# An MLP row norm applied after its first product instead of before it

**Profiler page.** How to read it: one execution, slowest core, us unless ns; L and a number is a source line. 1 busy time by engine, 2 the same in 40 slices (tenths; PEclk the granted TensorE clock), 3 DMA queues, 4 the chain that set the end, 5 groups by cost and what they waited for, 6 DMA issues and landing times. The chain is left out here.

```text
span 740.4 us, 11722 instructions; the slowest of 8 cores (733.1 to 740.4 us)
## 1 busy us (share of the span) xinstructions
PE 693.8 (94%) x4712; PEld 650.7 (88%) x4712; DVE 503.1 (68%) x672; ACT 387.3 (52%) x585; POOL 104.7 (14%) x106
## 2 busy tenths in 40 slices
PE   3999889999999999999999999999999679699996
PEld 2999789999999999999999999999988557578884
DVE  3874796657656765765575576567577777589884
ACT  4653564544454454445345444534556755477772
POOL 1222121042014004101400420140020000000000
PEclk9999999999999999999999999999999798899999
DMA  8532421014002301400230140023049999999940
GB/s 247 193 116 64 151 71 58 31 38 135 29 1 80 121 1 42 131 30 1 77 124 1 38 135 29 2 77 96 6 167 289 335 327 339 322 296 337 341 168 29
DMA packets 23846, 93.91 MB, mean 127 GB/s; under 512 B 4576, under 2 KB 7648, under 8 KB 18160
## 3 DMA queue, kind: packets, MB, share of 16 engines
q1 hardware_dynamic: 23792, 93.17, 38.7%
HBM read 88.37 MB, written 0.52 MB: 120 GB/s over the span
## 5 line engine op out<-in xcount | busy, mean ns | idle before, releaser
L439 PE MATMUL banks<-w_lo,hn_hi 128*128 128x256 f32 (+1 forms) x576 | 163.9, 284 | 0.6 <-DVE w_lo L818 0.5
L441 PE MATMUL banks<-w_hi,hn_hi 128*128 128x256 f32 (+1 forms) x576 | 162.3, 282 | 0.0
L440 PE MATMUL banks<-w_hi,hn_lo 128*128 128x256 f32 (+1 forms) x576 | 162.1, 281 | 0.0
L425 PE MATMUL banks<-hn_hi,w_lo 128*128 128x344 f32 (+1 forms) x384 | 125.7, 327 | 1.2 <-DVE w_lo L818 1.2
L426 PE MATMUL banks<-hn_lo,w_hi 128*128 128x344 f32 (+1 forms) x384 | 123.3, 321 | 0.0
L427 PE MATMUL banks<-hn_hi,w_hi 128*128 128x344 f32 (+1 forms) x384 | 122.8, 320 | 0.0
L1342 DVE TENSOR_TENSOR f_lo<-wide_slots,f_hi 128x2048 fp32r<-128x2048 f32 x44 | 100.5, 2291 | 21.0 <-ACT f_hi L1284 20.5
L439 PEld LDWEIGHTS banks<-w_lo,hn_hi 128*128 128x128 f32 (+1 forms) x576 | 102.5, 178 | 2.6 <-issue 0.9
L440 PEld LDWEIGHTS banks<-w_hi,hn_lo 128*128 128x128 f32 (+1 forms) x576 | 102.6, 178 | 1.7
L441 PEld LDWEIGHTS banks<-w_hi,hn_hi 128*128 128x128 f32 (+1 forms) x576 | 102.6, 178 | 1.5
L1284 ACT ACTIVATE f_hi<-wide_slots 128x2048 fp32r<-128x2048 f32 x44 | 84.0, 1911 | 25.0 <-PE banks L1267 19.1
(11 more groups left out here) (164 smaller groups left out, 1345.6 us busy)
## 6 DMA issues: line engine op xcount, KB each, us to landing
wide_slots<-in_w_rows SPq DMA_DIRECT2D x44, 1024.0 KB, 12.7
w_raw<-in_w_units SPq DMA_DIRECT2D x58, 512.0 KB, 5.1
rope<-rope SPq DMA_DIRECT2D x64, 43.0 KB, 1.9
att<-in_x SPq DMA_DIRECT2D x4, 512.0 KB, 12.8
rope<-in_w_units SPq DMA_DIRECT2D x3, 512.0 KB, 5.3
mask<-in_w_units SPq DMA_DIRECT2D x3, 512.0 KB, 4.6
rope<-rope SPq DMA_DIRECT2D x32, 44.0 KB, 1.9
outs<-in_x SPq DMA_DIRECT2D x2, 512.0 KB, 14.4
```

The lines of the kernel that those rows point to most:

```text
L425: pe.matmul(out, lo(slot, k, P), x_hi, start=(k == 0), stop=False)
L439: pe.matmul(out, x_hi, lo(slot, k % 4, 2 * P), start=(k == 0), stop=False)
L440: pe.matmul(out, x_lo, hi(slot, k % 4, 2 * P), start=False, stop=False)
L441: mm = pe.matmul(out, x_hi, hi(slot, k % 4, 2 * P), start=False, stop=(k == KT - 1))
```

**Starting point.**

- time, median of 3 runs: 740.88 us (740.63 to 751.15)
- time of the profiled execution: 742.21 us
- its span, slowest core (cores 733.1 to 740.4): 740.4 us
- TensorE matmuls busy: 693.8 us (94%)
- VectorE busy: 503.1 us (68%)
- ScalarE busy: 387.3 us (52%)
- high part of a weight slot, ScalarE, line 1284: 44 times, mean 1911 ns
- low part of a weight slot, VectorE, line 1342: 44 times, mean 2291 ns
- moved by DMA: 93.91 MB, mean 127 GB/s

**Computes.**

```python
def rmsnorm(x, g):
    y = x * lax.rsqrt(jnp.mean(x * x, axis=-1, keepdims=True) + EPS)
    return y * g

ua = oa @ w_out_a                                # 1024 x 1024
ub = ob @ w_out_b                                # 1024 x 1024
merged = sigmoid(ga) * ua + sigmoid(gb) * ub
h = h + merged @ w_out                           # 1024 x 1024
hm = rmsnorm(h, norm_mlp_g)
h = h + square(relu(hm @ w_up)) @ w_down         # 1024 x 4096, 4096 x 1024
return rmsnorm(h, norm_final_g)
```

**Change tried.** The turned rows are now residual times gain, without the inverse root mean square. `relu` is scaled by the inverse mean square instead, and the product of the unscaled positive part with it gives the square. Each half of the rows is added, multiplied by the gain and turned by itself. The steps from the second half of `w_out_a` on have another order: a "front" does the first two tiles of a half, the half proper then the other two; `w_up` runs one product further ahead of `w_down`. The low parts of five slots are placed by a table of their own. The slots in memory follow the new order.

```diff
--- before.py
+++ after.py
@@ -1138,13 +1138,15 @@
         return [("turn", x, g, 0)]
 
     steps = turn_of("ob", 0) + turn_of("ob", 1) + halves("ub", 0) + turn_of("oa", 0) + turn_of("oa", 1) + halves("ub", 1) + halves("ua", 0)
-    steps += [("half", "ua", 1, 0)] + turn_of("m", 0) + [("half", "ua", 1, 1), ("half", "wo", 0, 0), ("half", "wo", 1, 0)] + turn_of("m", 1)
-    steps += [("half", "wo", 0, 1), ("half", "wo", 1, 1)] + turn_of("hm", 0) + turn_of("hm", 1) + halves("up", 0)
-    steps += [("half", "up", 1, 0)] + turn_of("r", 0) + [("half", "up", 1, 1)]
+    steps += [("half", "ua", 1, 0)] + turn_of("m", 0) + [("half", "ua", 1, 1), ("half", "wo", 0, 0)] + turn_of("m", 1)
+    steps += [("half", "wo", 1, 0), ("half", "wo", 0, 1), ("front", "wo", 1, 1)] + turn_of("hm", 0) + [("half", "wo", 1, 1)]
+    steps += [("front", "up", 0, 0)] + turn_of("hm", 1) + [("half", "up", 0, 0), ("half", "up", 1, 0), ("half", "up", 0, 1), ("half", "up", 1, 1)]
+    steps += [("half", "up", 2, 0)] + turn_of("r", 0) + [("half", "up", 2, 1)]
     for f in range(1, FC):
-        steps += halves("up", f) if f > 1 else []
+        steps += halves("up", f + 1) if 1 < f < FC - 1 else []
         steps += [("half", "dn", f - 1, 0)] + turn_of("r", f) + [("half", "dn", f - 1, 1)]
     steps += halves("dn", FC - 1)
+    fronts = {t[1:] for t in steps if t[0] == "front"}
     turn_no = {t[1:3]: n for n, t in enumerate([t for t in steps if t[0] == "turn"])}
     using = [t[1:] for t in steps if t[0] == "half"]
     slot_of = {t: n for n, t in enumerate(using)}
@@ -1184,11 +1186,16 @@
             first = at
             while steps[first][0] == "turn":
                 first -= 1
+            if steps[first][0] == "front":
+                return []
             return [slot_of[steps[first][1:]] + RING2]
         for x, g, i in using:
             last = x != "dn" and i == 1
             count += not last
             slot_used.append((done, product_no[x, g] + 1) if last else (w_used, count))
+
+        wo = slot_of["wo", 0, 0] + RING2
+        LOW_SPLITS = {("wo", 1, 0): (), ("wo", 0, 1): (wo + 1,), ("wo", 1, 1): (wo + 2,), ("up", 0, 0): (wo + 3, wo + 4)}
 
         def high_part(n):
             return w_hi[:, n % RING2, :]
@@ -1219,7 +1226,7 @@
                     load_w(n)
                 for half in range(2):
                     c = slice(half * BANK, (half + 1) * BANK)
-                    sp.wait_ge(normed, half + 2)
+                    sp.wait_ge(normed, half + 3)
                     sp.dma_start(out[:, c], y[:, c]).then_inc(stored, 16)
                 sp.wait_ge(stored, 32)
 
@@ -1234,7 +1241,7 @@
                     elif x == "m":
                         pe.wait_ge(merged_done, g + 1)
                     elif x == "hm":
-                        pe.wait_ge(normed, 1)
+                        pe.wait_ge(normed, g + 1)
                     elif x == "r":
                         pe.wait_ge(emptied, product_no["up", g] + 1)
                     src = r[:, g % 2, :] if x == "r" else source[x][:, g * BANK:(g + 1) * BANK]
@@ -1242,7 +1249,7 @@
                         mm = pe.transpose(ps[:, T_BANKS[no % 2], i * P:(i + 1) * P], src[:, i * P:(i + 1) * P], ident[:, :])
                     mm.then_inc(turned, 1)
 
-                def half(x, g, i):
+                def half(x, g, i, tiles4):
                     slot = slot_of[x, g, i]
                     ring = slot % RING2
                     if x == "dn":
@@ -1254,24 +1261,27 @@
                         first, last = i == 0, i == 1
                         if first and product_no[x, g] >= 4:
                             pe.wait_ge(emptied, product_no[x, g] - 3)
-                    if g == 0 or x == "dn":
+                    if g == 0 or x == "dn" or rows == "hm":
                         pe.wait_ge(lo_done, turn_no[rows, tiles] + 1)
                     if slot == slot_of["dn", 0, 0]:
                         pe.wait_ge(squared, 1)
                     pe.wait_ge(*split_done(slot))
                     x_hi, x_lo = turned_rows(rows, tiles, 0), turned_rows(rows, tiles, 1)
-                    for k in range(4):
+                    for k in tiles4:
                         kc, wc = slice(k * P, (k + 1) * P), slice(k * BANK, (k + 1) * BANK)
                         pe.matmul(bank, x_hi[:, kc], w_lo[:, ring, wc], start=(first and k == 0), stop=False)
                         pe.matmul(bank, x_lo[:, kc], w_hi[:, ring, wc], start=False, stop=False)
                         mm = pe.matmul(bank, x_hi[:, kc], w_hi[:, ring, wc], start=False, stop=(last and k == 3))
-                    mm.then_inc(slot_used[slot][0], 1)
+                    if tiles4[-1] == 3:
+                        mm.then_inc(slot_used[slot][0], 1)
 
                 for kind, x, g, i in steps:
                     if kind == "turn":
                         turn(x, g)
+                    elif kind == "front":
+                        half(x, g, i, (0, 1))
                     else:
-                        half(x, g, i)
+                        half(x, g, i, (2, 3) if (x, g, i) in fronts else (0, 1, 2, 3))
 
             @block.scalar
             def _(act):
@@ -1303,6 +1313,8 @@
                     if n:
                         act.wait_ge(emptied, len(product_no))
                     act.activation(junk, x_rows[:, :], ACT.Square, accum_out=ssum[:, n:n + 1]).then_inc(squared, 1)
+
+                def row_root(n):
                     act.wait_ge(meaned, n + 1)
                     act.activation(rstd[:, n:n + 1], ssum[:, n:n + 1], ACT.Sqrt).then_inc(rooted, 1)
 
@@ -1311,7 +1323,9 @@
                     act.wait_ge(done, no + 1)
                     if f >= 2:
                         act.wait_ge(emptied, no - 1)
-                    act.activation(relu[:, f % 2, :], ps[:, no % 4, :], ACT.Relu).then_inc(relued, 1)
+                    if f == 0:
+                        act.wait_ge(inverted, 1)
+                    act.activation(relu[:, f % 2, :], ps[:, no % 4, :], ACT.Relu, scale=rstd[:, 0:1]).then_inc(relued, 1)
 
                 for g in range(2):
                     high("ob", g)
@@ -1321,17 +1335,20 @@
                 for n in range(2, RING2):
                     split(n)
                 for at, (kind, x, g, i) in enumerate(steps):
+                    if kind == "front":
+                        continue
                     if x == "ob":
                         continue
                     if kind == "turn":
-                        if x == "hm" and g == 0:
+                        high(x, g)
+                        if x == "hm" and g == 1:
                             row_norm(0)
-                        high(x, g)
                     elif x == "up" and i == 1:
                         rectify(g)
                     for n in splits_behind(at):
                         split(n)
                 row_norm(1)
+                row_root(1)
 
             @block.vector
             def _(dve):
@@ -1368,6 +1385,9 @@
                         dve.tensor_tensor(x_rows[:, c], bank, x_rows[:, c], ALU.add).then_inc(emptied, 1)
                         dve.wait_ge(emptied, no + 1)
                         dve.sem_inc(added, 1)
+                        if g == 0:
+                            dve.wait_ge(gains_loaded, 32)
+                        dve.tensor_tensor(y[:, c], x_rows[:, c], gain[:, c], ALU.mult).then_inc(normed, 1)
                     else:
                         dve.wait_ge(relued, g + 1)
                         if g >= 2:
@@ -1375,12 +1395,12 @@
                         dve.scalar_tensor_tensor(out=r[:, g % 2, :], in0=bank, scalar=0.0, in1=relu[:, g % 2, :],
                                                  op0=ALU.max, op1=ALU.mult).then_inc(emptied, 1)
 
-                def row_rstd(n):
+                def row_mean(n):
                     dve.wait_ge(squared, n + 1)
                     dve.tensor_scalar(ssum[:, n:n + 1], ssum[:, n:n + 1], 1.0 / D, EPS, ALU.mult, ALU.add).then_inc(meaned, 1)
-                    dve.wait_ge(rooted, n + 1)
-                    dve.reciprocal(rstd[:, n:n + 1], rstd[:, n:n + 1]).then_inc(inverted, 1)
-                    dve.wait_ge(inverted, n + 1)
+
+                def row_inverse(n, of):
+                    dve.reciprocal(rstd[:, n:n + 1], of[:, n:n + 1]).then_inc(inverted, 1)
 
                 def row_scale(n, row_gain, c):
                     dve.scalar_tensor_tensor(out=y[:, c], in0=x_rows[:, c], scalar=rstd[:, n:n + 1], in1=row_gain[:, c],
@@ -1398,24 +1418,29 @@
                 for n in range(2, RING2):
                     split(n)
                 for at, (kind, x, g, i) in enumerate(steps):
+                    if kind == "front":
+                        continue
                     if x == "ob":
                         continue
                     if kind == "turn":
-                        if x == "hm" and g == 0:
-                            dve.wait_ge(gains_loaded, 32)
-                            row_rstd(0)
```

(18 more changed lines are left out.)

**Forecast.** TensorE was taken as busy nearly everywhere except its idle time on the row norm. Removed 10.5 us, minus 1.5 us added, gave net 9 us if the weights keep up: 732.0 us predicted, range 729.0 to 737.0.

**Effect.** Change in run time: -0.86%.

The changed kernel takes 734.37 us (median of 7 runs, 732.45 to 738.99), the kernel before 740.9 us (7 runs). The ratio is 0.9914, with a 95% interval of 0.9895 to 0.9933: between 5.0 and 7.8 us faster, under 2%. The forecast had been 9 us. In some runs the cores of one die show a lower granted clock and the time is longer; the ratios leave such runs out, the medians do not.

The account below looks back on a forecast made before the run.

Parts of the forecast that it names:

- Removed: waits of 5.2 and 1.8 us, and 3.5 us of clock: TensorE's idle times on the row norm and the second half of merged rows, plus clock lost around them: 10.5 us saved.
- Added: one wait of about 1 us behind a split, 0.3 at the turn, a little clock: New TensorE waits: low part of the first half behind VectorE's 2.3 us weight split, and the turn: 1.5 us lost.
- The loads take perhaps half a microsecond.: At the kernel's end, weight loads falling behind the earlier TensorE were to cost about half a microsecond.
- A few more before it waits itself.: Beyond some 8 us forward, where splits start waiting for loads, TensorE could come a few us further before waiting itself.
- Some 5 us of new waits per turn, 745 us.: Bad case, thought unlikely: new turns find VectorE inside a split and clock falls twice more, or loads fall behind at once.

**Why the prediction was right in kind and 2.5 us too high.**

The forecast was 9 us faster (732.0 of 741 us, range 729 to 737); measured were 6.5 (5.0 to 7.8). The main cause of the gain is the one it named: TensorE no longer stands idle on the row norm with its clock halved behind it. Between the first turn of the merged rows and the first turn of the squared-relu rows it is 11.1 us further on, mean of eight cores, and the waits of 5.2 and 1.8 us in this stretch have shrunk to 0.3 and nothing on the slowest core.

- **"Removed: waits of 5.2 and 1.8 us, and 3.5 us of clock" (10.5 us).** Right in its terms, and low: 9.0 us were forecast net of the new waits, and 11.1 came. The forecast read the waits off the slowest core, where the smaller one, for the second half of the merged rows, is among the shortest; the means of the eight cores are 5.4 and 2.4 us. What the waits leave of the 11.1 us, some 3.7 by difference (an estimate), fits the 3.5 us of clock. With the turn of that second half alone moved one half earlier, and the norm left as it was, TensorE's way from the first turn of the merged rows to that of the norm's rows shrank from 25.1 to 22.1 us, and the kernel took 738.92 instead of 741.35 us.
- **"Added: one wait of about 1 us behind a split, 0.3 at the turn, a little clock" (1.5 us).** The waits were 0.7 and 0.3 us, and no clock was lost: it was granted at 1.00 through both. As the kernel before had 0.6 us of the first one already, this term was about 1.1 us too large.
- **"The loads take perhaps half a microsecond."** This is the term that was mis-sized, and the 732.0 us do not even contain it (740.9 less 9 is 731.9): the loads took 2.9 us on the mean core, 1.4 to 4.9 by core. The forecast had counted that TensorE could come some 8 us forward before splits wait for loads. It came 11 forward, and from 678.8 us on ScalarE, on the slowest core, waited for loads nine times, 8.9 us, where before it had not waited at all.
- **"A few more before it waits itself."** Here is the reason for the wrong size. The forecast took split weights as the only thing that late loads delay, and so the split slots ahead of TensorE as a cushion. But ScalarE and VectorE go through their lists in order, and the turned squared-relu rows pass them behind the same splits. The new order had also taken two halves of up from between the seventh turn and its use, leaving one half of 2.8 us. Every core's TensorE waited there for the rows, not for weights: 2.0 us in the mean, 1.8 on the slowest core. On that core and two others the clock then fell, to 0.66 in the 5 us behind the wait, which cost some 1.6 us more; on the other five it stayed at 1.00.
- **Shown, not argued:** with half the bytes of the late slots left unloaded, the wait goes and the kernel takes 731.64 us (ratio to before 0.9857). With all the bytes, and the last two turns moved two halves and one half earlier, it goes on six cores and leaves 0.5 us on two: 731.51 us (0.9863), while ScalarE still waits for loads as long as in the changed kernel. Either cure alone is enough, so the loss needed both the late loads and the short lead. Half the bytes in the kernel before change nothing (741.64 us, ratio 1.0015).
- **"Some 5 us of new waits per turn, 745 us."** This did not come: the new turns of the unscaled rows cost 1 us of waiting between them.

What stays open: in the traces the slowest core gains 7.8 us and the mean core 8.4, but the medians of the times only 6.5. Which core ends last changes from run to run, and the start of the first turn of this stage lies between 573 and 579 us by core. Over the runs the slowest core ends 3.0 us behind the mean core before and 4.0 us behind it after (medians), so a microsecond of the gain goes into this spread; that the loss at the end differs by core would fit, but no run was made on it. Nor does a run tell the late norm from the new order of the halves around it.

**What to carry to other kernels.**

A bubble (a stretch in which the engine stands idle) that is taken away moves everything behind it forward, loads excepted: before counting the whole bubble as gain, compare the landing of the last loads with the start of the work that uses them (in the kernel before about 712 and 722 us), and expect waits as soon as the gain passes it. Late loads do not only delay what reads them; on engines that go through one list in order, as here, they delay everything queued behind that read, so look for the shortest lead on those engines, and issue what has slack (here two transpositions) earlier. A scale by row that a later elementwise step can carry need not stand ahead of a product.

**What the runs showed of the hardware.**

The length of an idle time did not by itself decide whether TensorE lost clock. In the changed kernel, on the slowest core, the clock stayed at 1.00 across 625 to 630 us with 0.3 and 0.7 us of waiting in it, while the idle time of 1.8 us before 712 us was followed by matmuls at half speed (start to start 0.427 us, then 0.233 us), some 8 of them, about 1.6 us lost. At the same wait on the other cores, the 5 us behind it had a granted clock of 0.66 after 2.5 and 3.0 us of idle time, but of 1.00 after 1.1, 1.4, 1.9, 2.1 and 2.2 us. The Trainium skill, page "TensorE: Matmul & The Clock Gate", section "Wait — 56ns, not 53.3ns?", gives for back-to-back matmuls 426.7 ns for 512 columns at the low level, which this trace shows, and 215.7 ns at the high one, where this trace, with a new weight tile for each matmul, has 233 ns; the measurement decides here.

With all eight cores of the changed kernel loading, each moved 333 to 352 GB/s in the stretches shown above between 625 and 700 us, at a DMA share of about 1.0. The Trainium skill, page "HBM Reference", section "Specifications (TRN2)", states an effective 358 GB/s per core, and the trace lies just under it.
